# Last mixer of an eight-core decoder kernel: other homes and other load times for the query and own tiles

### Which function is being tuned?

```python
x = x + conv_ffn(hn, w_up, conv_w, conv_b, w_down)      # second FFN of the first block
...
h_res = concat([meta, x])                               # 16 + 256 tokens
z = _rmsnorm(h_res, norm_mix) @ w_in                    # "mix_in": columns, then the values
mq, mk, mv, mo, mi, mf, fq, fk, fv, ff = split(z)       # mq, fq, mo: own tokens only ("own tiles")
qk = silu(_causal_dwconv(concat([mq, mk]), conv_qk))
y_m = _mlstm(mq, mk, mv, mo, mi + b_i, mf + b_f, m_out_norm)
y_f = _forgetting_attention(fq, fk, fv, ff + b_ff, g_q, g_k)
h_res = h_res + concat([y_m, y_f]) @ w_out              # "mix_o", "out_ahead"
xb = _rmsnorm(h_res, norm_ffn)
qh = xb @ w_query                                       # 1024 -> 2048: 16 "query tiles"
scores = einsum('thpc,hpnc->thpn', qh, keys)            # top-k of them picks the experts
ids, gate = ...
act = gelu(einsum('ted,td->te', u_emb[ids], xb))
out = h_res + einsum('te,ted->td', gate * act, v_emb[ids])
```

### What was edited?

Fourteen query tiles instead of thirteen go to homes outside the ring, in the order in which these homes come free; the two tiles of `early` and the four over the mixer's input, whose last reader is the last value tile, are no longer homes. The five own tiles are sent for within the second FFN. The seven query tiles that went out together now go behind the value tiles in9, in10 and in11, and the last five behind two steps of the attention. One more output tile gets a home of its own, and their loads stand behind in12 in the sync queue. VectorE copies `fqrow` ahead of the split of tile 10 and no longer behind it. (`_` with the size `SPARE` only moves `x_pT`.)

```diff
--- before.py
+++ after.py
@@ -78,12 +78,13 @@
 
 SHIFT64 = 16
 GRING = 20
-AHEAD_FREE, AHEAD_X, AHEAD_LATE = 5, 2, 6
-AHEAD = AHEAD_FREE + AHEAD_X + AHEAD_LATE
+OWN_HOMES, SCORE_HOMES, HIDDEN_HOMES, X_HOMES, ROW_HOMES, KEY_HOMES = 5, 1, 1, 2, 2, 3
+AHEAD = OWN_HOMES + SCORE_HOMES + HIDDEN_HOMES + X_HOMES + ROW_HOMES + KEY_HOMES
+OWN_LOAD = 30
 
 MIX_ORDER = "in0 in1 in2 in3 in4 in5 in6 fq1 in7 fq2 fq3 in8 og0 in9 og1 in10 og2 in11 og3 in12 in13 in14 in15".split()
 OWN_ORDER = "q0 q1 q2 q3 fq0".split()
-OUT_RING = 6
+OUT_RING = 5
 OUT_ORDER = (4, 5, 6, 7, 0, 1, 2, 3)
 PEER_ORDER = (3, 4, 5, 6, 7, 0, 1, 2)
 
@@ -322,9 +323,10 @@
         colw = sb("colw", [P, 64])
         ids = sb("ids", [P, 2 * PK], U32)
         causal = sb("causal", [P, 3, P], BF16)
-        (keysT, qhT, scs, scs2, tv, ti, cand, cand2, tops, topi, pa, pb, slot, kf, eq, ix, dots, gel, wexp, x_pT), peer_end = carve(
+        SPARE = 224
+        (keysT, qhT, scs, scs2, tv, ti, cand, cand2, tops, topi, pa, pb, slot, kf, eq, ix, dots, gel, wexp, _, x_pT), peer_end = carve(
             GRING * D, 2 * PH * NKEY, 2 * PH * OWN, 4 * NKEY, 4 * NKEY, 4 * PK, 4 * PK, 2 * PK * PK, 2 * PK * PK, 2 * PK, 2 * PK,
-            2 * PK, 2 * PK, 4 * PK, 4 * PK, 2 * PK * PK, 4 * PK, 2 * PK, 2 * PK, 2 * PK, KC * OWN)
+            2 * PK, 2 * PK, 4 * PK, 4 * PK, 2 * PK * PK, 4 * PK, 2 * PK, 2 * PK, 2 * PK, SPARE, KC * OWN)
         keysT = keysT.rearrange("p (i n) -> p i n", n=NKEY)
         prow = scs2
         (x_own, ysel, _, xsn, xgain, x_rep), _ = carve(NKEY * SEQ - 5 * D, D, KC * OWN, D - KC * OWN, D, D, D)
@@ -358,18 +360,22 @@
         ahead_in = sem("ahead_in")
 
 
-        cand_at = GRING * D + 2 * PH * (NKEY + OWN) + 8 * NKEY + 8 * PK
-        assert 4 * PK * PK >= D
-        assert 13 * D <= mix_at - 2 * D and mix_end <= mix_at - 2 * D and peer_end <= NKEY * SEQ - 6 * D and 4 * D <= 2 * KC * L2
-        ahead = [arena[:, at:at + D] for at in (mix_at - 2 * D, mix_at - D, NKEY * SEQ - 6 * D, cand_at)]
+        scores_at = GRING * D + 2 * PH * NKEY
+        cand_at = scores_at + 2 * PH * OWN + 8 * NKEY + 8 * PK
+        tops_at = cand_at + 4 * PK * PK
+        lin_at = 4 * L2 + 2 * FALL + 3 * D
+        assert 2 * PH * OWN + 4 * NKEY >= D and 4 * PK * PK >= D and peer_end - KC * OWN - tops_at >= D
+        assert 4 * L2 + 2 * FALL >= KEY_HOMES * D and 9 * L2 >= ROW_HOMES * D
+        assert mix_end <= mix_at - 2 * D and peer_end <= NKEY * SEQ - 6 * D
+        x_flat = xT[:, :, :].rearrange("p a b -> p (a b)")
+        ahead = [arena[:, at:at + D] for at in (mix_at - 2 * D, mix_at - D, cand_at, NKEY * SEQ - 6 * D, tops_at, scores_at)]
         ahead += [over("ahead_hT", [P, D], "hT_pad", 0, F32)[:, :]]
-        x_flat = xT[:, :, :].rearrange("p a b -> p (a b)")
-        ahead += [x_flat[:, i * D:(i + 1) * D] for i in range(AHEAD_X)]
-        ahead += [arena[:, mix_at + i * D:mix_at + (i + 1) * D] for i in range(4)]
-        ahead += [early[:, 0, :], early[:, 1, :]]
+        ahead += [x_flat[:, i * D:(i + 1) * D] for i in range(X_HOMES)]
+        ahead += [arena[:, lin_at + i * D:lin_at + (i + 1) * D] for i in range(ROW_HOMES)]
+        ahead += [arena[:, i * D:(i + 1) * D] for i in range(KEY_HOMES)]
         assert len(ahead) == AHEAD
         own_home = dict(zip(OWN_ORDER, ahead))
-        out_home = [xsn, xgain]
+        out_home = [x_own, xsn, xgain]
 
 
 
@@ -734,7 +740,7 @@
                 if n >= RING:
                     sp.wait_ge(tile_done, n + 1 - RING)
                 sp.dma_start(ring[:, n % RING, :], stream[n]).then_inc(w_loaded[n % RING], 16)
-                if n == mixed_at("in8"):
+                if n == mixed_at("in12"):
                     sp.wait_ge(sums_done, 6)
                     for i, home in enumerate(out_home):
                         sp.dma_start(home, stream[plan["out_ahead"][0] + i]).then_inc(once_in, 16)
@@ -1169,7 +1175,7 @@
             def own_tile(label):
 
                 if label in own_home:
-                    pe.wait_ge(ahead_in, 16 * AHEAD_FREE)
+                    pe.wait_ge(ahead_in, 16 * OWN_HOMES)
                     return v3(own_home[label], 512)
                 n = mixed_at(label)
                 w_wait(pe, n)
@@ -1429,7 +1435,7 @@
                         if i < in_ring:
                             w_wait(pe, first + i)
                         else:
-                            pe.wait_ge(ahead_in, 16 * (AHEAD_FREE + AHEAD))
+                            pe.wait_ge(ahead_in, 16 * (OWN_HOMES + AHEAD))
                     w = ring[:, (first + i) % RING, :] if i < in_ring else ahead[i - in_ring]
                     last = nc.tensor.matmul(strip(0, s, 512), xpv[:, k, :], w[:, (s % 2) * 512:(s % 2 + 1) * 512],
                                             start=(turn_ == 0), stop=(turn_ == KC - 1), tile_position=(0, s * OWN))
@@ -1957,22 +1963,32 @@
                                                    bcast(par(("pe_k", "pe_v")[b])[:, ls].unsqueeze(2), CB // 4, NCMP), ALU.add)
                     if g == NKV - 1 and q == 1:
                         last.then_inc(blk_ok, 1)
+            def query_tiles(first, count):
+
+                for i in range(first, first + count):
+                    pool.dma_start(ahead[i], stream[n_tiles + i]).then_inc(ahead_in, 16)
+
+            pool.wait_ge(tile_done, plan["ffn1"][0] + OWN_LOAD)
+            for i in range(OWN_HOMES):
+                pool.dma_start(ahead[i], stream[plan["own_ahead"][0] + i]).then_inc(ahead_in, 16)
+            pool.wait_ge(ahead_in, 16 * OWN_HOMES)
             rows_wait(pool, "ffn1")
-            for i in range(AHEAD_FREE):
-                pool.dma_start(ahead[i], stream[plan["own_ahead"][0] + i]).then_inc(ahead_in, 16)
+            query_tiles(OWN_HOMES, SCORE_HOMES + HIDDEN_HOMES)
             pool.wait_ge(xn_ok, OWN_X)
             pool.wait_ge(small_done, GH + 3)
-            pool.wait_ge(ahead_in, 16 * AHEAD_FREE)
-            for i in range(AHEAD_FREE, AHEAD_FREE + AHEAD_X):
-                pool.dma_start(ahead[i], stream[n_tiles + i]).then_inc(ahead_in, 16)
+            pool.wait_ge(tile_done, mixed_at("in9") + 1)
+            query_tiles(OWN_HOMES + SCORE_HOMES + HIDDEN_HOMES, X_HOMES)
             pool.wait_ge(pq_done, FQ0_DONE)
-            for i in range(AHEAD_FREE):
-                pool.dma_start(ahead[i], stream[n_tiles + i]).then_inc(ahead_in, 16)
+            pool.wait_ge(tile_done, mixed_at("in10") + 1)
+            query_tiles(0, 3)
+            pool.wait_ge(tile_done, mixed_at("in11") + 1)
+            query_tiles(3, OWN_HOMES - 3)
             pool.wait_ge(og_ok, 1)
             nc.gpsimd.tensor_tensor(og, og, par("g_m"), ALU.mult).then_inc(og_g_ok, 1)
-            pool.wait_ge(tile_done, at("mix_in", 15) + 1)
-            for i in range(AHEAD_FREE + AHEAD_X, AHEAD):
-                pool.dma_start(ahead[i], stream[n_tiles + i]).then_inc(ahead_in, 16)
+            pool.wait_ge(gm_done, 3)
+            query_tiles(AHEAD - KEY_HOMES - ROW_HOMES, ROW_HOMES)
+            pool.wait_ge(fmax_ok, 2)
+            query_tiles(AHEAD - KEY_HOMES, KEY_HOMES)
 
             for n in range(4 * PK):
                 if n < 2 * PK and n % 8 == 0:
@@ -2540,9 +2556,9 @@
             last.then_inc(mconv_ok, 1)
             dve.wait_ge(r_ok, 8)
             nc.vector.tensor_tensor(ysel, ysel, bcast(r_rows[:, bass.ds(first_own, OWN)].unsqueeze(1), KC, OWN), ALU.mult).then_inc(xn_ok, 1)
-            split_lo(dve, "mix_in", 10)
             dve.wait_ge(tile_done, mixed_at("fq3") + 1)
             nc.vector.tensor_copy(fqrow, ps[:, 1, 0:P]).then_inc(qrow_ok, 1)
+            split_lo(dve, "mix_in", 10)
             mix_taps(2)
             dve.wait_ge(qt_done, 2)
             nc.vector.tensor_copy(fall[:, 4 * L2:FALL], ps[:, 0, 0:4 * OWN]).then_inc(fq_in, 1)
```

### Where does the old version spend its time?

How to read it: one execution, slowest core, us unless ns; L and a number is a source line. 1 busy time by engine, 2 the same in 40 slices (tenths; PEclk the granted TensorE clock), 3 DMA queues, 4 the chain that set the end, 5 groups by cost and what they waited for, 6 DMA issues and landing times.

```text
span 949.6 us, 16423 instructions; the slowest of 8 cores (939.0 to 949.6 us)
## 1 busy us (share of the span) xinstructions
PE 792.5 (83%) x6656; PEld 707.9 (75%) x6656; DVE 677.9 (71%) x1178; ACT 477.0 (50%) x818; POOL 110.9 (12%) x121
## 2 busy tenths in 40 slices
PE   4999999999999999999999999999999797600002
PEld 4877699999999998768889999999988455200000
DVE  3695468877888889954447988888766562496675
ACT  4565457655555667974747655556563432100000
POOL 0000000000000006200000000000011001077760
PEclk9999999999999999998999999999999798755555
DMA  8552255555555555243027555555576836099994
GB/s 286 172 191 96 68 177 171 185 182 194 182 189 188 183 177 153 90 154 113 1 93 233 182 191 184 186 191 181 192 237 198 281 135 218 11 282 330 310 339 159
DMA packets 48315, 172.87 MB, mean 182 GB/s; under 512 B 5520, under 2 KB 6928, under 8 KB 47984
## 3 DMA queue, kind: packets, MB, share of 16 engines
q1 hardware_dynamic: 35616, 126.19, 40.5%
q0 software_dynamic: 11808, 43.00, 13.9%
q10 hardware_dynamic: 816, 2.63, 1.0%
HBM read 170.62 MB, written 0.13 MB: 180 GB/s over the span
## 4 chain that ended last, share of the span: by engine, by line
PE 72%; DVE 8%; POOL 8%; DMA 6%; issue 4%; ACT 2%; POOLq 0%; DVEq 0%; SPq 0%; ACTq 0%
PE ps L592 10%; PE ps L594 10%; PE ps L593 10%; POOL arena L1983 7%; PE ps L622 6%; PE ps L620 6%; PE ps L621 6%; PE ps L1345 2%; DMA arena<-peer_v,ids 2%; PE ps L838 2%; DMA ring<-stream 2%; DMA early<-stream 2%; DVE ring_lo L577 2%; PE ps L639 1%; PE ps L1086 1%
## 5 line engine op out<-in xcount | busy, mean ns | idle before, releaser
L592 PE MATMUL ps<-ffn_x_hi,ffn_hi 128*128 128x256 f32 x672 | 188.7, 281 | 0.0
L594 PE MATMUL ps<-ffn_x_hi,ring_lo 128*128 128x256 f32 x672 | 188.4, 280 | 0.0
L593 PE MATMUL ps<-ffn_x_lo,ffn_hi 128*128 128x256 f32 x672 | 187.4, 279 | 0.0
L577 DVE TENSOR_TENSOR ring_lo<-ring,ffn_hi 128x1024 fp32r<-128x1024 f32 x132 | 160.2, 1218 | 3.3 <-ACT ffn_hi L570 3.1
L570 ACT ACTIVATE ffn_hi<-ring 128x1024 fp32r<-128x1024 f32 x132 | 138.8, 1055 | 35.9 <-PE ps L622 29.9
L592 PEld LDWEIGHTS ps<-ffn_x_hi,ffn_hi 128*128 128x128 f32 x672 | 126.1, 188 | 0.1
L593 PEld LDWEIGHTS ps<-ffn_x_lo,ffn_hi 128*128 128x128 f32 x672 | 126.2, 188 | 0.0
L594 PEld LDWEIGHTS ps<-ffn_x_hi,ring_lo 128*128 128x128 f32 x672 | 125.9, 187 | 0.0
L1477 PE MATMUL ps<-arena 128*32 128x256 f32 x32 | 3.8, 569 | 115.6 <-DMA arena<-peer_v,ids 115.5
L622 PE MATMUL ps<-hT_hi,ring_lo 128*128 128x256 f32 x352 | 99.0, 281 | 0.0
L621 PE MATMUL ps<-hT_lo,ffn_hi 128*128 128x256 f32 x352 | 98.7, 280 | 0.0
(11 more groups left out here) (597 smaller groups left out, 1984.0 us busy)
## 6 DMA issues: line engine op xcount, KB each, us to landing
ring<-stream SPq DMA_DIRECT2D x232, 512.0 KB, 4.0
arena<-stream POOLq DMA_DIRECT2D x12, 512.0 KB, 9.5
prm<-params SPq DMA_DIRECT2D x1, 1060.0 KB, 15.1
xT<-x_in ACTq DMA_DIRECT2D x2, 512.0 KB, 6.6
arena<-keys ACTq DMA_DIRECT2D x1, 1024.0 KB, 9.1
ahead_hT<-stream POOLq DMA_DIRECT2D x2, 512.0 KB, 16.1
xT<-stream POOLq DMA_DIRECT2D x2, 512.0 KB, 4.5
arena<-stream SPq DMA_DIRECT2D x2, 512.0 KB, 7.7
```

Source lines behind the costliest of these rows:

```text
L577: nc.vector.tensor_tensor(ring_lo[:, n % RING, :], ring[:, n % RING, :], W_HI[name][tile % HI].bitcast(F32), ALU.subtract).then_inc(lo_ok, 1)
L592: nc.tensor.matmul(ps[:, bank, 0:width], w_hi[:, c, :], x_hi[:, c, :], start=(c == 0), stop=False)
L593: nc.tensor.matmul(ps[:, bank, 0:width], w_hi[:, c, :], x_lo[:, c, :], start=False, stop=False)
L594: last = nc.tensor.matmul(ps[:, bank, 0:width], w_lo[:, c, :], x_hi[:, c, :], start=False, stop=(c == KC - 1))
```

### What were the times without the change?

| | before |
|---|---|
| median of 3 runs | 950.64 us (949.75 to 950.72) |
| profiled execution, its own time | 951.41 us |
| its span, slowest core | 949.6 us (cores 939.0 to 949.6) |
| PE busy | 792.5 us, 83% |
| DVE busy | 677.9 us, 71% |
| ACT busy | 477.0 us, 50% |
| POOL busy | 110.9 us, 12% |

### What was predicted before the run?

The prediction took TensorE to set the last mixer's pace except in two waits for loads. From 950.6 us it took at most 6.3 + 8.5 = 14.8 and added back 2.5: about 938 us, range 934 to 943.5.

### What happened to the run time?

Faster: a run takes 1.4% less time than it did.

| | before | changed |
|---|---|---|
| median | 950.19 us (4 runs) | 937.15 us (4 runs) |
| ratio | | 0.9858 (95% interval 0.9839 to 0.9878) |
| profiled execution | 951.41 us | 936.57 us |
| its span, slowest core | 949.6 us | 934.8 us |
| mean span of the eight cores | 943.3 us | 928.8 us |

The kernel is 13 to 14 us faster; the prediction was 938 us. The medians count every run, but the ratios leave out a few in which one die ran at a lower clock, such as 953.89 us among the four of the changed kernel. Run again on another chip beside a kernel before of 954.53 us it took 939.02 us (0.9849, 0.9822 to 0.9875).

A forecast was written before the change was run, and what follows sets the result against it.

The forecast's parts named there:

- TensorE waits in two places, both on the chain that ends last, 14.8 us together: Last mixer: waits of 6.3 us at the values' start and 8.5 us at the query product; at most 14.8 us to gain.
- Seven query tiles travel beside the late ring tile: Start of the values: seven query tiles crowd the ring, DMA 0.94 busy at 285 GB/s; a ring tile takes 9.32 us.
- The copy of `fqrow` stands ahead of the split and the seven tiles no longer crowd the ring: about 6 us: Start of the values: TensorE goes on with the next value tile, without its 6.3 us wait; gain about 6 us.
- The last five tiles leave some 10 us or more before the values end; TensorE needs them 8.5 us before they land today, so this brings about 8 us: Query product: sending the last five query tiles earlier removes the 8.5 us wait; gain about 8 us.
- Take 2.5 us back for a late tile in the crowded values: Values: twelve more query tiles raise traffic to 313 GB/s, so a ring or last query tile may come late; costs 2.5 us.
- The loads in the second FFN cost nothing: Second FFN: loads run where TensorE is full and should cost nothing.
- Strongest way to the other side: two stalls of 9.3 us in the crowded values: Values: TensorE stalls at two ring tiles, 9.3 us each, gains stay: 954.4 us; chance of slower by over 0.2%: 0.03.

### Why was the prediction right, and which of its steps were not?

The prediction was 938 us (934 to 943.5); the kernel took 937.15 us where it had taken 950.19, ratio 0.9858 (0.9839 to 0.9878). The main cause of the gain: TensorE's two waits for data in the last mixer went, 6.3 us at the start of the values and 8.5 us at the query product on the slowest core. The first went because query tiles no longer travel beside the ring tiles (those of the weight stream) that are needed next: with the pace of the seven tiles alone changed, the kernel took 945.92 us beside 954.53 (0.9924), the first wait fell from 5.9 to 1.8 us on the average of the cores, and the list of experts' rows was ready 6.4 us earlier on the average of the cores, in traces from different groups of runs. The second went in part because the last five tiles leave earlier, which is shown, and in part, as far as is known, because less is in flight behind the values.

The steps:

- *TensorE waits in two places, both on the chain that ends last, 14.8 us together.* Right. The 8.5 us wait is gone, the 6.3 us one is 0.4 us, and the list of experts' rows of that core is ready 13.7 us earlier; its span is 14.8 us shorter. On the average of the cores the list is ready 14.5 us earlier.
- *Seven query tiles travel beside the late ring tile.* Five did. On the slowest core two of the seven had left at 716 us and landed within 5.1 us; the late ring tile was sent for at 736.53 us, just behind the other five (732.9 to 735.8 us).
- *The copy of `fqrow` stands ahead of the split and the seven tiles no longer crowd the ring: about 6 us.* The sum held, half of the reason failed. With the copy alone moved, the kernel took 949.26 us beside 949.83 (0.9992): the wait came back, 3.7 to 7.0 us long, at the next sums, behind a ring tile that took 14.90 us to land. With everything but the copy, it took 936.82 us beside the changed kernel's 939.02. The order of VectorE's work brought no gain that these runs can tell; the late ring tiles were the cause, and VectorE's queue only the place where it showed.
- *The last five tiles leave some 10 us or more before the values end; TensorE needs them 8.5 us before they land today, so this brings about 8 us.* The size was right, the reason only in part. Two left 14 us before the end and three 7 us, and all landed in time. With these five sent for at the old time, in their new homes, the wait was 2.2 us on the average of the cores and not 7.3. The earlier issue is worth these 2 us; the other 5 had gone by what else the change did, most likely because about three tiles fewer are in flight then.
- *Take 2.5 us back for a late tile in the crowded values.* It came: with 314 GB/s in the values, ring tile in13 took 12.27 us to land and TensorE waited 2.7 us (0 to 3.0 us on the cores). But the prediction blamed twelve more query tiles, and the tiles that decided it were others: three output tiles stood right ahead of in13 in the sync queue. With these three sent for four value tiles earlier, in13 landed in 5.4 us, that wait was gone on all cores and the kernel took 932.68 us (0.9802 of its kernel before, 0.9754 to 0.9851, against 0.9858 and 0.9849 for the change, each measured in a group of its own). The wait is shown to go; that the time falls below the change's is likely, but the intervals overlap.
- *What the sum left out: the clock behind a wait.* On the slowest core three groups of matmuls took 6.58 us behind the first wait and 3.98 us without it, and the first 24 of the query product 4.63 us against 2.71: 4.5 us more gained. The new wait costs the same way there: its three groups take 5.97 us at a granted clock of 0.50, where they took 3.23 us with no wait ahead. So that core's account to the list of rows is -5.9 - 2.6 + 2.7 + 2.7 - 8.5 - 1.9 = -13.5 us, and 13.7 were measured. The 2.5 us set aside were really 5.4, and the 14.8 really 18.9 (5.9, 2.6, 8.5 and 1.9). Two terms that were too small cancelled: that the sum came so near is in part luck.
- *The loads in the second FFN cost nothing.* Right: TensorE is busy for 25.00 of 25.00 us beside them, at a DMA share of 0.89 instead of 0.56.
- *Strongest way to the other side: two stalls of 9.3 us in the crowded values.* Not seen; the longest new wait was 3.0 us in this trace and 4.1 us in the run repeated on another chip.

That loads of GpSimd's queue slow those of the sync queue is shown by the run that changed their pace alone: two ring tiles that took 9.3 and 14.3 us to land with five query tiles sent for just ahead of them took 5.0 and 6.5 us without. Over the whole changed kernel the median is 3.7 us. The Trainium skill ("DMA: Bandwidth & Descriptors", "Issuing engines are not separate DMA queues") says that transfers started from the sync and GpSimd engines run on the same 16 DMA engines and interleave; the trace agrees.

### What carries over to other kernels?

When a wait is released by an engine that works in order, look one step further back for a transfer before reordering that engine: moving the copy alone only moved the wait. Prefetches that are not needed yet should leave behind the tile that is needed next, and not right ahead of it in the same queue. Price a wait of 5 us or more on TensorE with the slower matmuls behind it: behind the wait at the query product, 5.7 to 8.5 us on the eight cores, the first 24 pieces took 4.3 to 5.4 us, where they take 2.71 us on all cores of the changed kernel.

### What did the runs show that was not expected?

- A short wait may or may not bring the lower clock. In the changed kernel core 0 (a wait of 2.7 us) and core 1 (1.6 us) ran at or near a granted clock of 0.50 behind it, core 2 (2.2 us) and core 6 (3.0 us) at 1.00. Core 3, which had no wait in the values, ran at 0.72 from 754 to 760 us.
- In the changed kernel the eight cores together moved 310 to 338 GB/s each at a DMA share of 0.95 to 1.00 for 36 us (750 to 786 us). On core 0 the seven ring tiles sent for at that load took 12.0 us to land in the median, against 3.7 us over the whole kernel. TensorE waited for none of these seven; the one that it felt, in13, was sent for at 746.51 us, just before.
